# Two weight units loaded behind the experts, two more expert pairs gathered by rows, one unit loaded amid attention

## What was changed

Layer 1 brings pairs 2 to 5 by rows instead of pairs 3 and 4. The two units of layer 2's first input block are no longer issued ahead of pair 6's down matrices, but behind the last expert unit of layer 1, ahead of those of the second block. Their splits move with them: on ACT behind pair 7's copy of `hidT`, ahead of its `y_hi`; on DVE behind the loop over the pairs, ahead of pair 7's `y_lo`. In layer 2 the first expert unit (a half of the first gate matrix, in `FREE_SLOT`) is issued between the output projection's second and third unit, instead of behind its fourth. No slot, no size and no other order changes.

```diff
--- before.py
+++ after.py
@@ -66,7 +66,7 @@
 FIRST_T = 20
 
 BACK = [3, 0, 5]
-BY_ROWS = [(3, 4), (2, 3, 4, 5, 6)]
+BY_ROWS = [(2, 3, 4, 5), (2, 3, 4, 5, 6)]
 
 
 def by_rows(l, i):
@@ -546,15 +546,14 @@
                         else:
                             load_unit(IN[l][2 * b + half], src_proj(W_IN[l], b, half), F)
 
-            def load_experts(l):
+            def load_experts(l, ahead):
                 attention_over = ranks_over = False
                 for i in range(MPAIRS):
                     for kind in "gud":
-                        if l == 0 and i == MPAIRS - 2 and kind == "d":
-
-                            load_in(1, range(1))
                         for half in range(2):
                             for j, U in enumerate(couple(l, i, kind, half)):
+                                if U is ahead:
+                                    continue
                                 if (U.slot >= RAW + HI and U.slot != FREE_SLOT or (l == 1 and U.slot in (4, 5))) and not attention_over:
 
                                     attention_over = True
@@ -567,14 +566,19 @@
                                 load_unit(U, src_moe(l, 2 * i + j, kind, half))
                 if l == 0:
 
-                    load_in(1, range(1, 2))
+                    load_in(1, range(2))
 
             for l in range(2):
                 load_in(l, range(2 * l, IN_BLOCKS[l]))
+                ahead = couple(1, 0, "g", 0)[0] if l == 1 else None
                 for b in range(OUT_BLOCKS):
+                    if b == 1 and l == 1:
+
+                        assert ahead.slot == FREE_SLOT
+                        load_unit(ahead, src_moe(1, 0, "g", 0))
                     for half in range(2):
                         load_unit(OUT[l][2 * b + half], src_proj(W_OUT[l], b, half), F)
-                load_experts(l)
+                load_experts(l, ahead)
 
                 sp.wait_ge(L["flag_ready"], BEFORE[l]["flag_ready"] + 1)
                 flag_v = sp.value_load(flag[0:1, 0:1])
@@ -1106,10 +1110,6 @@
                         if i + 1 not in BY_ROWS[l]:
                             copy_slots(i + 1)
                             slots_T(i + 1)
-                    elif l == 0:
-
-                        split_hi(IN[1][0])
-                        split_hi(IN[1][1])
                     act.wait_ge(L["hT_done"], B["hT_done"] + i + 1)
                     A_(hidT[:, :, :].rearrange("p k n -> p (k n)"), ps[:, 2, :], ACT.Copy).then_inc(L["hT_copied"], 1)
                     if l == 0 and i == MPAIRS - 2:
@@ -1119,6 +1119,10 @@
                         take_gates(i + 1)
                         if i + 1 in BY_ROWS[l]:
                             slots_T(i + 1)
+                if l == 0:
+
+                    split_hi(IN[1][0])
+                    split_hi(IN[1][1])
                 outputs_hi(MPAIRS - 1)
 
                 act.wait_ge(L["flag_ready"], BEFORE[l]["flag_ready"] + 1)
@@ -2192,8 +2196,6 @@
                     if l == 0 and i == MPAIRS - 1:
                         dve.wait_ge(fox["wf_hi"], 1)
                         v.tensor_tensor(w_f_lo[:, :, :], w_f[:, :, :], w_f_hi[:, :, :].bitcast(F32), ALU.subtract).then_inc(fox["wf_lo"], 1)
-                        split_lo(IN[1][0])
-                        split_lo(IN[1][1])
                     dve.wait_ge(units_used, matrix_end(l, i, "u"))
                     dve.wait_ge(L["silu_done"], B["silu_done"] + i + 1)
                     dve.wait_ge(L["slot_gated"], B["slot_gated"] + i + 1)
@@ -2208,6 +2210,10 @@
                         take_pickT(i + 1)
                         if i + 1 in BY_ROWS[l]:
                             slots_T(i + 1)
+                if l == 0:
+
+                    split_lo(IN[1][0])
+                    split_lo(IN[1][1])
                 outputs_lo(MPAIRS - 1)
                 add_back(MPAIRS - 1, range(TILES))
 
```

## The program it belongs to

```python
for i in range(DEPTH):                      # DEPTH = 2
    hp, hs = rms_norm(xp, norm_mix[i]), rms_norm(xs, norm_mix[i])
    yp, ys = mixer(hp), mixer(hs)           # layer 1: differential attention, layer 2: forgetting attention
    xp, xs = xp + yp, xs + ys
    tok = concatenate([xp, xs])             # 320 tokens
    m = hier_moe(rms_norm(tok, norm_ffn[i]), ...)
    xp, xs = xp + m[:256], xs + m[256:]

def hier_moe(t, ...):                       # top-1 of 4 groups, then top-2 of its 4 experts
    for e in range(16):
        hid = silu(t @ w_gate[e]) * (t @ w_up[e])      # 1024 -> 512
        y = y + gates[:, e:e + 1] * (hid @ w_down[e])  # 512 -> 1024
```

## Where the time went without the edit

| what | value |
|---|---|
| three timed runs | 915.0, 916.46, 917.33 us (median 916.46) |
| the profiled execution | 913.41 us |
| its span | 911.5 us |
| TensorE (PE) busy | 888.5 us, 97% of the span |
| DVE, ACT, POOL busy | 410.7, 308.4, 157.3 us |
| granted clock of TensorE | 9 tenths or more in all 40 slices, 0.997 of full speed in the mean |
| DMA traffic | 271.04 MB, 297 GB/s over the span; up to 424 GB/s in the slices in which experts run |

### Profiler output for the unedited kernel

One profiled execution on the slowest core, in us unless ns is written; L12 is line 12 of the kernel. 1 busy time (PEld: TensorE's weight loads), 2 busy tenths in 40 slices (PEclk: granted clock), 3 DMA queues, 4 the chain that ended last, 5 costly groups with the idle time before them and its releaser, 6 DMA issues.

```text
span 911.5 us, 11871 instructions
## 1 busy us (share of the span) xinstructions
PE 888.5 (97%) x4592; PEld 536.1 (59%) x4592; DVE 410.7 (45%) x847; ACT 308.4 (34%) x650; POOL 157.3 (17%) x220
## 2 busy tenths in 40 slices
PE   8999999999999999999999999999999999999997
PEld 5877766786443344443678777777884344444433
DVE  6667467435132233233558644766352123322224
ACT  5554578624111111112254445675242111111110
POOL 3433233310000000000321254561010000000000
PEclk9999999999999999999999999999999999999999
DMA  9845541378999999999634364456898999999994
GB/s 299 297 137 183 164 171 59 144 268 366 392 424 421 420 423 422 419 414 420 224 101 139 125 206 138 144 149 198 372 381 321 419 422 421 423 421 424 420 423 178
DMA packets 56653, 271.04 MB, mean 297 GB/s; under 512 B 5841, under 2 KB 6081, under 8 KB 32018
## 3 DMA queue, kind: packets, MB, share of 16 engines
q1 hardware_dynamic: 47698, 242.14, 67.4%
q0 software_dynamic: 8896, 28.09, 9.4%
HBM read 260.44 MB, written 9.77 MB: 296 GB/s over the span
## 4 chain that ended last, share of the span: by engine, by line
PE 86%; DVE 5%; DMA 5%; ACT 2%; issue 1%; POOL 0%; SPq 0%; ACTq 0%; DVEq 0%; POOLq 0%
PE ps L1639 23%; PE ps L1657 12%; PE ps L1148 6%; PE ps L1149 6%; PE ps L1150 6%; DMA w_extra<-in_moe_w_up 3%; PE ps L1671 2%; PE ps L1206 2%; PE ps L1207 2%; PE ps L1672 2%; PE ps L1440 2%; PE ps L1309 1%; PE ps L1617 1%; PE ps L1423 1%; DMA h_rows<-h 1%; PE ps L1306 1%
## 5 line engine op out<-in xcount | busy, mean ns | idle before, releaser
L1639 PE MATMUL ps<-w_extra,xT 128*64 128x512 f32 x512 | 162.5, 594 | 0.0
L1639 PE MATMUL ps<-w_raw,xT 128*64 128x512 f32 x320 | 141.7, 593 | 1.3 <-DMA w_extra<-in_moe_w_up 1.3
L1764 DVE TENSOR_TENSOR w_lo<-w_raw,w_hi 128x2048 fp32r<-128x2048 f32 x31 | 70.6, 2287 | 49.5 <-ACT w_hi L800 49.5
L1639 PEld LDWEIGHTS ps<-w_raw,xT 128*64 128x64 f32 x320 | 43.3, 137 | 72.6 <-issue 72.6
L1639 PE MATMUL ps<-w_more,xT 128*64 128x512 f32 x192 | 85.3, 594 | 0.2 <-DMA w_extra<-in_moe_w_up 0.2
L1657 PE MATMUL ps<-w_extra,hidT 128*64 128x512 f32 x240 | 82.8, 596 | 0.5 <-ACT hidT L1114 0.5
L1639 PEld LDWEIGHTS ps<-w_extra,xT 128*64 128x64 f32 x512 | 50.2, 137 | 49.5 <-issue 49.4
L1148 PE MATMUL ps<-w_hi,hT_hi 128*128 128x512 f32 x192 | 78.2, 407 | 0.2 <-DVE hT_lo L1788 0.2
L1149 PE MATMUL ps<-w_lo,hT_hi 128*128 128x512 f32 x192 | 75.8, 395 | 0.0
L1150 PE MATMUL ps<-w_hi,hT_lo 128*128 128x512 f32 x192 | 75.8, 395 | 0.0
L1657 PE MATMUL ps<-w_raw,hidT 128*64 128x512 f32 x168 | 75.7, 597 | 0.0
(11 more groups left out here) (328 smaller groups left out, 1693.1 us busy)
## 6 DMA issues: line engine op xcount, KB each, us to landing
w_extra<-in_moe_w_up SPq DMA_DIRECT2D x35, 1024.0 KB, 16.4
w_extra<-in_moe_w_down SPq DMA_DIRECT2D x30, 1024.0 KB, 17.8
w_extra<-in_moe_w_gate SPq DMA_DIRECT2D x29, 1024.0 KB, 14.5
w_raw<-in_moe_w_gate SPq DMA_DIRECT2D x25, 1024.0 KB, 16.7
w_raw<-in_moe_w_down SPq DMA_DIRECT2D x21, 1024.0 KB, 15.9
w_raw<-in_fox_w_in SPq DMA_DIRECT2D x16, 1024.0 KB, 5.3
w_raw<-in_moe_w_up SPq DMA_DIRECT2D x15, 1024.0 KB, 13.5
w_more<-in_moe_w_up SPq DMA_DIRECT2D x14, 1024.0 KB, 21.2
```

The source lines that it names most:

```text
L1639: ins = mm(ps[j * CAP:(j + 1) * CAP, bank, :], xT[:, kb, j * CAP:(j + 1) * CAP], buffer(U.slot)[:, k * F:(k + 1) * F], start=(kb == 0), st ...
L1764: v.tensor_tensor(w_lo[:, U.slot, :], w_raw[:, U.slot, :], w_hi[:, U.hslot, :].bitcast(F32), ALU.subtract).then_inc(lo_ready, 1)
```

## A guess before measuring

In layer 1's experts TensorE and the DMA engines were both taken as full. Late way back +1.9 and clock +1.7 gave +3.6 us: 917.0 for the profiled execution, 920.1 on the median's scale, range 915.0 to 922.5.

## Timing with the edit

New time over old: 1.0053, so slower.

The changed kernel takes 919.6 us (median of 20 runs, 916.42 to 925.38); the kernel before took 915.1 in 20 runs beside it (911.52 to 919.75). The ratio is 1.0053, with a 95% interval of 1.0034 to 1.0073: slower by 3 to 7 us. The change makes layer 1's matmuls shorter, as it says, and the kernel longer. The profiled execution after took 919.01 us, its span is 917.2 (before 911.5), and the mean granted clock is 0.990 (before 0.997).

A forecast was written before the change was run, and what follows sets the result against it.

The forecast's parts named there:

- Two pairs by rows: Layer 1's experts: pairs 2 and 5 by rows save TensorE 1.56 us each, 3.12 us; down matmuls end at 436.66.
- Gathers 2.5 us of DMA: Layer 1's weight stream: two more gathers take 2.5 us of DMA, so the second moved unit lands at 437.5.
- case of free gathers: End of layer 1: gathers cost the DMA nothing, second moved unit lands at 435.0; with a steady clock 915.9 us.
- The splits and the start of the way back: End of layer 1: y_lo waits for the moved units' splits; way back starts 1.9 us later, TensorE idle 5.6 us.
- The clock: End of layer 1: TensorE's clock halves after the idle time, costing 1.7 us; bounds 0 and 3.4.
- Rival (a): End of layer 1: late units, but the clock stays at 2.4 GHz; +1.9 us, 918.4; chance 0.20.
- Everything behind "at no cost": Layer 2, from its first projection matmul to the end: length unchanged; wrong if it changes by over 1 us.
- The early unit: Layer 2's attention: the first gate unit issued earlier costs and gains 0; bounds of the cost 0 and 2.5 us.
- Rival (d): Layer 2's attention: early unit makes bias rows 2.5 us later, 2 of it reaches TensorE; +5.6, 922.1; chance 0.08.
- rival (c): End of layer 2: early unit removes TensorE's last weight wait of 1.3 us; +2.3, 918.8; chance 0.10.
- Rival (b): End of layer 1: moved units land before the splits matter, saved matmuls arrive; -3.1 us, 913.3; chance 0.12.

The follow-up runs named there:

- e4: The kernel before with pairs 2 to 5 of layer 1 by rows, loads and splits left where they were: 918.73 us, ratio 1.0031.
- e3: The changed kernel with only layer 1's pairs 3 and 4 by rows, as before; moved loads, splits and early unit kept: 920.2 us, ratio 1.0064.
- e1: The changed kernel with the moved units' splits put behind pair 7's y_hi and y_lo: 916.18 us, ratio 1.0012.
- e2: The changed kernel with 13 more fillers on TensorE ahead of pair 7's matmuls back: 918.18 us, ratio 1.0027.
- e6: e1 with the third input block's two units of layer 2 issued only after TensorE's first transposes of layer 2: 914.8 us, ratio 0.9991.
- e5: The kernel before with only layer 2's first gate unit issued amid attention: 915.27 us, ratio 1.0007.
- e7: e6 with the first moved unit's splits in the gaps of pair 7's y chain: 914.01 us, ratio 0.9987.

## Review

### Why the prediction was right, and where it was off

The sign and the mechanism held; two terms of the sum were too small, the clock's by 1.0 us and the late way back's by 0.5.

- **Two pairs by rows, 3.12 us of TensorE.** Held for the most part: pairs 1 and 4 last 26.60 (249.34 to 275.94) and 26.61 (329.15 to 355.76). The experts are 216.19 - 213.43 = 2.76 us shorter, not 3.12; a wait of 0.2 us for a weight unit came up in pair 7, of the size that the prediction allowed for, and the rest is not assigned. That the last down matmul ends at 436.77, so near the 436.66 of the prediction, is in part luck, as this profile starts its experts 0.2 us earlier.
- **Gathers 2.5 us of DMA, landing 437.5.** Landed 437.84. e4 confirms the gathers' price: with the loads in the old place the last expert unit lands at 437.9 instead of 435.0 (2.9 later, or 2.4 counted from the start of the experts; 2.5 was expected), and TensorE waits 4.3 us in pair 7. e3 shows the limit of the step: with two gathers less the landing is not 435.0, as the prediction's case of free gathers has it, but 438.61, set by slots.
- **The splits and the start of the way back, +1.9.** The step was right, its size 0.5 short: the second `y_lo` ends at 443.30 and ended at 441.13 before, which is 2.4 us later counted from the start of layer 1's experts. TensorE was idle for 6.08 us (predicted 5.6). e1, which takes the splits away from there, removes the wait. e2, in which the clock holds, has the same amount: its boundary is 5.1 us over before's, less the 2.76 us saved in the changed kernel's experts.
- **The clock, +1.7: the term that was most off.** That it falls was right, the size was not. The prediction took one stretch of 3.4 us at half from the earlier trace rows; there were 6.8 us of it, two such stretches, its upper bound. They cost 2.7 us: from the first matmul back to layer 2's first projection the changed kernel takes 12.73 us and e2 10.01. The kernel before agrees with e2 where both are counted from the second matmul back, with 450.61 - 441.17 = 9.44 and 456.68 - 447.27 = 9.41. The clock fell when the wait was nearly over (up to 442.0 the windows show 1.00, from 442.0 to 442.5 0.54), so that the matmuls back and a part of the fillers ran slow. The Trainium skill, "TensorE: Matmul & The Clock Gate", section "HAM oscillation — how this bites in real kernels", is the page that the prediction set against this change: matmuls behind too long a wait for a DMA start cold. This trace agrees: behind the wait the clock is at 0.51. Rival (a), no fall, is out.
- **Everything behind "at no cost": not quite.** Layer 2 was to keep its length; it is 0.7 us longer, with one fall of the clock at 640 (3.4 us at half) that the profile of before lacks. The profile of e4, where no load or split is moved and no unit is early, has such a fall too, at 637.6, and that of e6, which has all the edits, has none, so it can't be put down to them; and e6's layer 2 is 0.6 us longer without it. What makes the 0.7 us stays open. It lies within the 1 us that the prediction allowed.
- **The early unit, 0.** e5 shows none that can be measured. Rival (d) saw rightly that the bias rows would come 2.5 us later (POOL waits 8.68 us after, 6.05 before), but TensorE had enough other work; rival (c) is out as well, the wait at the end is 1.1 us instead of 1.3.
- **Rival (b), the saved matmuls arrive**, is out for the changed kernel: the second unit landed at 437.84, not at 432.4. In the boundary and the experts e6 and e7 come near it (-2.3 and -2.7 us), with the splits behind the y chain and the stream ended where TensorE branches.

In sum +3.6 was predicted for the profiled execution and +5.6 measured, +4.5 between the medians of 20 runs each. The absolute time came out nearer (920.1 against 919.6) because the three runs of before lay 1.4 us above the 20 runs shown beside the result: a part of that closeness is chance.

### What to carry to other kernels

Where a load is moved behind others, look at the place of its consumers: an in-order engine that splits a late weight ahead of a result which the critical path needs makes the whole path wait for that landing (e1: 3.4 us back for moving the splits). Where TensorE and the DMA are both full, saved matmuls are worth something only if the bytes in front of them go too (e4), and bytes that are taken away from a place can open a hole if the next loads wait for slots (e3). An idle time of TensorE is priced with its clock: here that cost 2.7 us, more than the later start itself (2.4).

### What the runs showed of the hardware

- The stretch at half clock behind the wait of 6.08 us lasted 6.8 us, twice the 3.4 us of the earlier trace rows; in the changed kernel the clock fell inside the wait. In e3, with an idle time of 4.22 us, there is one of 3.4; there the clock was still at 1.00 when the matmuls went on at 443.61, and fell only some 1 us later, with TensorE busy.
- At the branch between the fillers and the transposes TensorE lost no time in seven of the nine profiles, 0.43 us in e3 and 2.76 us in e1, where the weight stream still moved 383 GB/s.
- The clock fell around 207 us, in layer 1's router, for 10.24 us in the profiles of e2 and e6, and not in those of before, after, e3 and e5, though no edit lies ahead of it. Where layer 1's experts start differs by more than 8 us between the nine profiles (222.90 in e5, 231.15 in e7), so the stretches above were measured from their own starts.
